# Eight-core encoder trunk: the squares of all token chunks ahead of the query weight splits, the root chain ahead of the gate copy

**Profiler page.** One profiled execution on the slowest core, in us unless ns is written; L12 is line 12 of the kernel. 1 busy time (PEld: TensorE's weight loads), 2 busy tenths in 40 slices (PEclk: granted clock), 3 DMA queues, 4 the chain that ended last, 5 costly groups with the idle time before them and its releaser, 6 DMA issues.

```text
span 414.2 us, 5843 instructions; the slowest of 8 cores (411.2 to 414.2 us)
## 1 busy us (share of the span) xinstructions
PE 400.0 (97%) x2159; PEld 324.2 (78%) x2159; DVE 261.9 (63%) x399; ACT 252.2 (61%) x389; POOL 43.1 (10%) x70
## 2 busy tenths in 40 slices
PE   7999899999999999999999999999999999999991
PEld 7776687878667799898898765766769989899980
DVE  3726851425568687767745867676787776765482
ACT  4759434353875667766557755575657766656461
POOL 2530014000032001110101000001000110101200
PEclk9999899999999999999999999999999999999997
DMA  7999998331189999999999999999999999999301
GB/s 228 295 332 345 342 301 246 103 101 52 53 227 285 297 340 343 348 315 317 343 348 332 309 336 347 296 337 352 235 289 313 309 322 332 314 328 333 121 8 55
DMA packets 31606, 112.17 MB, mean 271 GB/s; under 512 B 3880, under 2 KB 3912, under 8 KB 31568
## 3 DMA queue, kind: packets, MB, share of 16 engines
q1 hardware_dynamic: 29808, 107.23, 80.2%
q0 software_dynamic: 1472, 4.18, 3.8%
q10 hardware_dynamic: 288, 0.29, 0.2%
HBM read 109.80 MB, written 1.89 MB: 270 GB/s over the span
## 4 chain that ended last, share of the span: by engine, by line
PE 78%; DMA 9%; DVE 5%; ACT 4%; SPq 2%; issue 2%; ACTq 0%; DVEq 0%
PE banks L802 19%; PE banks L729 10%; PE banks L730 10%; PE banks L731 10%; PE banks L742 7%; DMA wraw<-in_wq 5%; PE banks L837 5%; PE banks L835 5%; PE banks L836 5%; DMA wraw<-in_ob 4%; DVE wlo L608 3%; PE banks L748 3%; ACT whi L1200 2%; PE banks L944 1%; PE banks L1120 1%
## 5 line engine op out<-in xcount | busy, mean ns | idle before, releaser
L608 DVE TENSOR_TENSOR wlo<-wraw,whi 128x1024 fp32r<-128x1024 f32 x131 | 158.7, 1237 | 92.4 <-ACT whi L1200 91.3
L1200 ACT ACTIVATE whi<-wraw 128x1024 fp32r<-128x1024 f32 x131 | 134.9, 1052 | 56.5 <-PE banks L731 33.6
L802 PE MATMUL banks<-xf,wraw 128*128 128x128 f32 x704 | 82.2, 275 | 0.0
L802 PEld LDWEIGHTS banks<-xf,wraw 128*128 128x128 f32 x704 | 80.9, 192 | 0.7
L729 PE MATMUL banks<-whi,xh 128*128 128x512 f32 (+1 forms) x184 | 74.7, 406 | 0.2
L731 PE MATMUL banks<-whi,xh 128*128 128x512 f32 (+1 forms) x184 | 70.8, 385 | 0.0
L730 PE MATMUL banks<-wlo,xh 128*128 128x512 f32 (+1 forms) x184 | 70.8, 385 | 0.0
L729 PEld LDWEIGHTS banks<-whi,xh 128*128 128x128 f32 x184 | 34.8, 189 | 10.3 <-issue 2.9
L730 PEld LDWEIGHTS banks<-wlo,xh 128*128 128x128 f32 x184 | 34.8, 189 | 7.9 <-issue 1.3
L731 PEld LDWEIGHTS banks<-whi,xh 128*128 128x128 f32 x184 | 34.6, 188 | 7.4
L742 PE MATMUL banks<-wraw,xf 128*128 128x512 f32 x80 | 37.1, 596 | 0.1
(11 more groups left out here) (246 smaller groups left out, 411.5 us busy)
## 6 DMA issues: line engine op xcount, KB each, us to landing
wraw<-in_a SPq DMA_DIRECT2D x44, 512.0 KB, 11.8
wraw<-in_v SPq DMA_DIRECT2D x44, 512.0 KB, 13.5
wraw<-in_d SPq DMA_DIRECT2D x32, 512.0 KB, 12.0
wraw<-in_e SPq DMA_DIRECT2D x12, 512.0 KB, 12.8
wraw<-in_wv SPq DMA_DIRECT2D x8, 512.0 KB, 20.0
wraw<-in_wo SPq DMA_DIRECT2D x8, 512.0 KB, 18.3
wraw<-in_out SPq DMA_DIRECT2D x8, 512.0 KB, 11.7
wraw<-in_ka SPq DMA_DIRECT2D x8, 512.0 KB, 12.7
```

The costliest lines, as they stand in the source:

```text
L608: ve.tensor_tensor(wlo[:, s, :], wraw[:, b % NRAW, :], fb(whi[:, s, :]), ALU.subtract).then_inc(w_split, 1)
L802: ins = mm(out["v"][:, cut(i, P)], wraw[:, b % NRAW, cut(k, P)], xf[:, k, :], start=(k == 0), stop=(k == KT - 1))
L1200: a(whi[:, s % NSP, :], wraw[:, c % NRAW, :], ACT.Copy).then_inc(w_high, 1)
```

**Old kernel.**

- device time, median of 3: 415.74 us (415.52 to 416.46)
- the profiled execution: its own time, span of the slowest core (6): 415.95 us, 414.2 us
- spans of cores 0 to 7: 411.2, 412.3, 412.5, 411.2, 411.2, 414.2, 414.2, 413.8 us
- busy share of PE, VectorE, ScalarE, GpSimd: 97%, 63%, 61%, 10%
- high half of a block on ScalarE (L1200), mean: 1052 ns
- low half of a block on VectorE (L608), mean: 1237 ns
- a matmul of 512 columns (L729, `whi`, `xh`), mean, overlapped with the next: 406 ns
- the three loads of `xtok`, issued at 6.8 to 7.8 us: from issue to landing: 15.1, 18.4, 19.5 us (least, median, most)
- TensorE's granted clock in 44 to 48 us on cores 0 to 7: 1.00, 1.00, 1.00, 1.00, 1.00, 0.68, 0.57, 1.00
- TensorE's longest wait in 20 to 75 us: 1.3 us for `wlo`, on cores 2, 5, 6 and 7 alike
- share of DMA time in 60 to 120 us; in 120 to 360 us (core 6): 0.43; 0.98 to 1.00

**Reference program.**

```python
def rmsnorm(x, g):
    x32 = x.astype(jnp.float32)
    y = x32 * lax.rsqrt(jnp.mean(x32 * x32, axis=-1, keepdims=True) + NORM_EPS)
    return (y * g.astype(jnp.float32)).astype(x.dtype)

def mlstm_layer(x, g_norm, w_in, b_gates, g_out, w_out, c0, n0, m0):
    ...
    proj = rmsnorm(x, g_norm) @ w_in
    q = proj[..., :s1] ...      # queries
    k = proj[..., s1:s2] ...    # keys
    v = proj[..., s2:s3] ...    # values
    o = proj[..., s3:s4]        # output gate
    gates = softcap(proj[..., s4:] + b_gates, GATE_SOFTCAP)
    li = gates[..., :H].transpose(0, 2, 1)
    lf = jax.nn.log_sigmoid(gates[..., H:]).transpose(0, 2, 1)
    ...
```

**Modification.** On ScalarE the squares of the own tokens and of the three earlier chunks now follow each other with no `prep` between them; the splits of blocks 4 to 7 are made after the root's Ln and Exp and the table load behind them. On VectorE the `prep` ahead of the mean is gone, the refinement of the root comes ahead of the copy of the gates, the low halves of blocks 4 to 6 lie between the two, and the one of block 7 comes right behind the copy.

```diff
@@ ScalarE, run_a @@
                     src = x if t == w else xtok[:, t, :]
                     for c in range(2):
                         sum_squares(src[:, cut(c)], ssq0[:, t, c:c + 1], sq0_ready)
-                    prep(b0 + min(t + 1, 3) if t < w else b0)
                 if r:
                     act.preload_act_table_set(LN_EXP)
                 act.wait_ge(ms0_ready, n + 1)
...
                 act.preload_act_table_set(EXP_TANH)
                 for g in range(4):
                     prep(b0 + g)
-                if w:
-                    prep(b0 + 4)
+                prep(b0 + 4)
                 act.wait_ge(rst0_ready, n + 1)
@@ VectorE, run_a @@
                 v.tensor_tensor(gsp[:, :, G_N:2 * G_N], graw[:, :, :], fb(gsp[:, :, 0:G_N]), ALU.subtract).then_inc(g_split, 1)
-                prep(b0 + min(w, 2))
                 ts = slice(0, w + 1)
                 dve.wait_ge(sq0_ready, 2 * (sum(q + 1 for k, q in RUNS[:r] if k == "A") + w + 1))
                 own.link(v.tensor_tensor(ms0[:, ts], ssq0[:, ts, 0], ssq0[:, ts, 1], ALU.add))
                 v.tensor_scalar(ms0[:, ts], ms0[:, ts], 1.0 / D, EPS, ALU.mult, ALU.add).then_inc(ms0_ready, 1)
-
-                u = USE[r, "gates"]
-                full(dve, u)
-                dve.wait_ge(xw_ready, KT * (n + 1))
-                v.tensor_copy(dec[0:2 * G_N, 0:w + 1, :], bank(u)[0:2 * G_N, 0:end].rearrange("p (t c) -> p t c", c=P)
-                              ).then_inc(gates_copied, 1)
                 dve.wait_ge(raw0_ready, n + 1)
                 own.link(v.tensor_tensor(tmp0[:, ts], raw0[:, ts], raw0[:, ts], ALU.mult))
...
                 v.tensor_scalar(rq0[:, :], rst0[:, w:w + 1], DK ** -0.5, None, ALU.mult).then_inc(rst0_ready, 1)
+                prep(b0 + 3)
+
+                u = USE[r, "gates"]
+                full(dve, u)
+                dve.wait_ge(xw_ready, KT * (n + 1))
+                v.tensor_copy(dec[0:2 * G_N, 0:w + 1, :], bank(u)[0:2 * G_N, 0:end].rearrange("p (t c) -> p t c", c=P)
+                              ).then_inc(gates_copied, 1)
+                prep(b0 + 4)
 
                 dve.wait_ge(gates_copied, n + 1)
                 dve.sem_inc(out_free[WHERE[u][0]], 1)
-                for g in range(1, 4):
-                    prep(b0 + g)
                 u = USE[r, "gt"]
                 full(dve, u)
```

**Estimate beforehand.** TensorE (busy 97%) was taken to bound the kernel, except between 41 and 44 us, where it waits. A gain of 0.4 plus about 1 us, capped by core 7, gave 414.4 us, range 412.9 to 415.9.

**After the run.** The kernel needs nearly the same time, 0.46% less.

The changed kernel takes 413.92 us (median of 6 runs, 413.54 to 414.47), the kernel before, beside it, 415.88 us (median of 6). The ratio is 0.9954, with a 95% interval of 0.9941 to 0.9967: about 2.0 us faster.

A forecast was written before the change was run, and what follows sets the result against it.

The forecast's parts named there:

- The wait that was to shrink: TensorE's waits between 41 and 44 us, 0.44 us for the gates' logarithm and 1.26 for block 8's low half, get shorter.
- Squares near 28.9 us, sum near 38.8, values near 43.2: ScalarE's squares, VectorE's gates' sum, then TensorE's values at these times; values 43.2 instead of 44.0, 0.8 us gained on core 6.
- The new wait at L877: TensorE waits some 0.6 us for the gates' copy, which ends near 36.7 instead of 35.47 us: a part given back.
- The gain reaches the end: DMA is 0.43 busy in 60 to 120 us, so the gain should last to the kernel's end.
- The cap by core 7: Core 7 (413.8 against 414.2 us) has no clock fall to spare and caps the sum: 0.4 plus about 1 us.
- The clock: The shorter gap may also spare cores 5 and 6 the clock's fall in 44 to 48 us, about 1.8 us.

**Why the prediction was right, and where it was off.**

In what follows a core's time 0 is TensorE's first product for the gates; the sum is VectorE's gates' sum, from which ScalarE makes tanh, exponential and logarithm ahead of the values (block 8 on); the squares are ScalarE's sums of squares of the three earlier token chunks.

The main cause of the gain is that ScalarE's squares of the earlier token chunks no longer stand behind the first query weight, while VectorE makes three low halves before it waits for the gates' products. Before, the squares ended 2.6 to 3.1 us after TensorE's first gates' product; now they end 0.4 to 2.7 us ahead of it, and the stretch from that product to the first product of the values fell from 13.11 to 11.96 us in the mean of eight cores. Each half alone loses: with the change's order on ScalarE but the copy ahead of the root's refinement and of the low halves the kernel took 418.72 us, and with VectorE's order alone 418.88 us, against 416.1 for the kernel before beside them, and 413.92 for the change.

**The wait that was to shrink: right.** The prediction named TensorE's waits between 41 and 44 us, 0.44 us for the logarithm and 1.26 for the low half of block 8. Behind the change the first is gone on all cores and the second is 0.56 at most. ScalarE had been the limit: it was busy from 29 to 45 us, with 4.86 us idle just before.

**Squares near 28.9 us, sum near 38.8, values near 43.2: right in order, and the size depends on the core.** Taken from the first gates' product, that is -2.0, 7.9 and 12.3 us; measured are -0.4 to -2.7, 6.55 to 8.84, and 10.99 to 13.28. What makes this spread is when the tokens land against the gates' product, and not the engines' order: the sum comes 9.2 us after the last square, with a floor of 6.55 behind the gates' products and their turning. The prediction worked from one core's landing time and had one value where there is a range. Its gain of 0.8 us on core 6 is 0.9 there and 1.15 in the mean. Part of that mean is the luck of one execution: two cores gained 2.3 and 1.9 us because their gates' products came 1.3 to 2.9 us later than the others'. By two limits, the sum 9.22 us behind the squares but not before 6.55, and the values 4.45 us behind the sum, the squares of the 40 cores profiled with this order on ScalarE (the change and four variants of it) give a start at 12.2 us in the mean, an estimate, so a gain near 1.0. The Trainium skill, "PSUM — Partial Sum Buffer", section "Engine vs sequencer instructions", says that the queues of ScalarE, VectorE and GpSimdE are strict FIFO. By that rule work behind a wait waits with it, and the trace agrees: before the change ScalarE of core 6 stood idle for 4.86 us until 29.00 us in front of a weight, while the tokens of all its squares had landed by 27.3 us (issued by 7.8, 19.5 to landing).

**The new wait at L877: its size was right, its meaning was wrong.** L877 is where TensorE turns the copied gates. The prediction put its wait for the copy at 0.6 us and called it a part given back, though its own chain from squares to values does not contain it. It is 0 to 1.2 us, 0.43 in the mean. With the copy moved up on VectorE, behind one low half instead of three, the wait was gone on every core and no core began the values sooner than the same squares give with the change. On the four cores with late squares the sum still ended 9.22 us behind them, so there the wait had cost nothing; on the other four the floor of the sum rose from 6.55 to 8.72 us, because the copy stood waiting and three low halves came behind it. The values began at 13.38 us in the mean, 1.4 later than with the change, of which about 0.7 us is the edit's, by an estimate with the two limits above, and the rest is later tokens. What does hang in front of the sum is block 7's low half: put behind it, the sum came 8.7 instead of 9.2 us after the squares, and the values 0.34 us sooner, about 0.3 of it the edit's.

**The gain reaches the end: right.** From the first product of the values to the last product it is 359.1 to 359.3 us on all eight cores after the change, as on five of them before. Nothing was given back later. The other kernels show the same the other way: when the values begin later, the cores' mean span grows by about as much.

| | values begin, mean of 8 cores in the profile | cores' mean span over the runs |
|---|---|---|
| kernel before | 13.11 us | 412.86 us (25 runs) |
| its wait of 1.26 us filled with transposes | 13.48 us | 412.76 us (12) |
| the change with one table load more | 13.64 us | 413.48 us (9) |
| the change, gates' copy ahead of refinement and low halves | 15.60 us | 415.12 us (4) |
| the change, splits between the squares again | 15.69 us | 415.50 us (6) |
| the change (its runs were made apart from the five above) | 11.96 us | 411.31 us (6) |

One table load more, 1.28 us, ahead of block 8's high half makes a kernel of 417.14 us, against 413.92 for the change. The Trainium skill, "ScalarE: Activation LUTs", section "What ACT_TABLE_LOAD costs", gives 1283 ns for the load and 1380 ns more for a drain. The trace agrees on the first, 1.28 us; the added wait was 1.42 us in all, so in this place the second did not show, and the measurement decides.

**The cap by core 7: this step was mis-sized.** The prediction took the cores' spans of one execution as fixed, let cores 5 and 6 come down to core 7, and added about 1 us: 1.4 in all, 414.4 us. Measured is 2.0, with 1.4 to 2.5 by the interval of the ratio, so the miss is at the edge of the noise. But the spans of one execution are not fixed: in 25 executions of the kernel before each of the eight cores was the slowest at least once. Over executions (25 of before, six of the change) the mean of the cores' spans fell from 412.86 to 411.31 us and that of the slowest core from 414.52 to 412.18. The distance from the mean to the slowest shrank from 1.7 to 0.9 us, and that is the term that was missing. Part of it can be read in the profile of before: on cores 5, 6 and 7 the way from the values to the last product was 360.7, 361.4 and 359.9 us instead of 359.1, with half clock at the start of the values on the first two. After the change no core shows that. The 359.9 us of core 7 came at a clock of 1.00, so not all of it is the clock's.

**The clock: left open as a gift, and it stays small.** Filling the wait of 1.26 us with work, which brought the values no sooner (13.48 against 13.11 us), came with a clock of 1.00 in 44 to 52 us on every core of the one profile and moved the time by a factor of 0.9994 (0.9978 to 1.0009), 0.1 us in the mean of the cores. The clocks of all executions say the same: over the whole span the cores' mean granted clock was 0.994 before and 0.994 with the change. Among the cores at 0.992 or more (169 of 200 before, 45 of 48 with the change) the mean span fell from 412.64 to 411.24 us, by 1.4 where all cores together fell by 1.55 us, and the slowest of them from 414.05 to 412.15, by 1.9 where the slowest of all fell by 2.3 us. So the earlier start of the values, and not the clock, carries most of the gain. Why these cores lie closer together after the change stays open.

**What to carry to other kernels.**

On an engine that works in order, put first what can run, and in front of a wait put all the work that is due behind it: here squares ahead of a split that waits for its weight, and low halves ahead of a copy that waits for products. Judge a new wait by what begins later because of it, not by its length: removing a wait of up to 1.2 us let no core begin sooner, and by estimate cost 0.7 us in the mean. And where the metric is the slowest of several cores, work out the change core by core from a common event in each core's own trace; landing times differ by more than the gain.

**What the runs showed that was not expected.**

- The slowest core can lose more than the mean. With one more table load than in the change the values began 0.53 us later than in the kernel before, the cores' mean span grew by 0.62 us, and the time by 1.07 us: the distance from the mean to the slowest core went from 1.7 to 2.2 us. Two cores of its profile had half clock behind the start of the values, and two waited near 273 us. Such a wait also comes without a fall of the clock and without a late start: in the kernel before with its 1.26 us wait filled, core 1 began the values at 13.33 us, waited 1.27 us there and took 361.1 us from the values to the last product instead of 359.1 (a view of TensorE's timeline on core 1). What brings it was not followed:

```profile
272.71 0.66 PE L748 MATMUL banks<-ident,qtk 128*128 128x128 f32 x4 [1.27 <-ACT qtk L1457]
```

- Waits of like length do not always bring the clock down. In the kernel before all eight cores waited 1.26 us ahead of the values, and the clock fell on two. With one table load more than in the change six cores waited 1.97 us there, and it fell on two of them. With a wait of 3.0 us ahead of the queries it fell on all eight, when the gates' copy stood first on VectorE; with splits between the squares a core that waited 2.99 us there fell to 0.50, and another that waited 3.25 us stayed at 1.00.
